# Zeros through TensorE before the first tokens, and own tokens by quarters of the contraction

**Profiler page.** The page is one execution under the profiler, slowest core; times in us unless marked ns, Lnnn a source line. Parts: engine busy times, 40 slices in busy tenths (PEclk is TensorE's granted clock), DMA queues, the critical chain, the costliest instruction groups (busy, mean ns, idle before and its releaser), DMA issues.

```text
span 931.0 us, 15584 instructions; the slowest of 8 cores (929.3 to 931.0 us)
## 1 busy us (share of the span) xinstructions
PE 895.5 (96%) x5814; PEld 501.5 (54%) x5904; DVE 464.9 (50%) x670; ACT 371.3 (40%) x546; POOL 74.1 (8%) x86
## 2 busy tenths in 40 slices
PE   4999999999999999999999999999999999999995
PEld 2786765558585876455544444444444444444442
DVE  3233446645465544754575455544833333333686
ACT  0103348752556235856652222222322222222575
POOL 5000000000000000000000000000000000000266
PEclk9999999999999999999999999999999999999998
DMA  9996112111200212111222122112195222200384
GB/s 127 159 162 97 24 24 35 24 24 24 47 13 1 47 24 35 24 23 24 47 43 48 26 43 46 26 38 40 24 200 156 37 38 40 40 1 1 104 282 181
DMA packets 21674, 55.83 MB, mean 60 GB/s; under 512 B 1760, under 2 KB 9952, under 8 KB 21216
## 3 DMA queue, kind: packets, MB, share of 16 engines
q0 software_dynamic: 16560, 36.97, 25.1%
q1 hardware_dynamic: 4752, 17.33, 5.4%
q10 hardware_dynamic: 288, 0.52, 0.1%
HBM read 83.39 MB, written 8.39 MB: 99 GB/s over the span
## 4 chain that ended last, share of the span: by engine, by line
PE 92%; ACT 2%; issue 2%; DMA 1%; DVE 1%; POOL 0%; DVEq 0%; ACTq 0%; POOLq 0%
PE pp L434 85%; PE pp L661 4%; PE pp L633 3%; DMA xO<-xo 1%; ACT PT L639 1%; ACT Uacc L690 1%; DVE ys L854 0%; ACT rz L692 0%; DVE PT L648 0%; DVE ob L892 0%; ACT junk L871 0%; ACT KT L499 0%; DVE Uacc L680 0%; DVE sd L861 0%; DVE ob L912 0%
## 5 line engine op out<-in xcount | busy, mean ns | idle before, releaser
L434 PE MATMUL pp<-xO,wr 128*128 128x512 bf16 x2363 | 530.3, 379 | 5.5 <-issue 2.2
L434 PEld LDWEIGHTS pp<-xO,wr 128*128 128x128 bf16 x2432 | 234.9, 98 | 280.2 <-issue 3.2
L639 ACT ACTIVATE PT<-pp 128x1024 bf16<-128x1024 f32 x96 | 93.1, 1021 | 96.1 <-PE pp L633 96.0
L434 PE MATMUL pp<-wr,xO 128*128 128x256 bf16 x768 | 89.1, 277 | 13.9 <-DMA xO<-xo 12.8
L479 DVE CAST V<-pp 128x512 bf16<-128x512 f32 (+1 forms) x74 | 48.4, 655 | 90.2 <-PE pp L434 90.1
L434 PEld LDWEIGHTS pp<-wr,xO 128*128 128x128 bf16 x768 | 81.3, 120 | 20.8 <-issue 15.0
L345 POOL DMA_DIRECT2D wr<-ws x54 | 28.8, 534 | 754.5 <-PE pp L434 596.3
L682 DVE TENSOR_TENSOR Uacc<-Uacc,pp 128x512 f32<-128x512 f32 x64 | 53.4, 871 | 66.4 <-PE pp L661 62.8
L827 DVE TENSOR_TENSOR mS<-pp,gcS 128x512 f32<-128x512 f32 x32 | 22.1, 692 | 116.8 <-PE pp L434 116.8
L648 DVE TENSOR_TENSOR PT<-PT,mk_bf 128x1024 bf16<-128x1024 bf16 x96 | 65.3, 691 | 24.5 <-ACT PT L639 22.1
L499 ACT ACTIVATE KT<-pp 128x512 bf16<-128x512 f32 x72 | 40.9, 582 | 76.9 <-PE pp L434 76.8
(11 more groups left out here) (58 smaller groups left out, 660.7 us busy)
## 6 DMA issues: line engine op xcount, KB each, us to landing
wr<-ws POOLq DMA_DIRECT2D x42, 512.0 KB, 6.0
xt<-xtok SPq DMA_DIRECT2D x16, 512.0 KB, 6.9
out<-ob SPq DMA_DIRECT2D x15, 512.0 KB, 3.0
xH<-xh POOLq DMA_DIRECT2D x4, 1024.0 KB, 57.4
wr<-ws POOLq DMA_DIRECT2D x8, 384.0 KB, 5.9
xO<-xo POOLq DMA_DIRECT2D x4, 512.0 KB, 17.1
xO<-xo POOLq DMA_DIRECT2D x2, 1024.0 KB, 33.5
wo<-wo POOLq DMA_DIRECT2D x2, 1024.0 KB, 20.7
```

Of the source, the lines that this page charges most:

```text
L434: inst = e.matmul(ps[bank][:, c0:c0 + n], lhs[k], rhs[k], start=(k == 0), stop=(k == len(lhs) - 1))
L639: S.add("act", lambda e: e.activation(out=PT[h][:, :], in_=pp[h][:, :], func=AF.Exp), writes=[("PT", h)], banks=[2 * h, 2 * h + 1])
```

**Starting point.**

| | us |
|---|---|
| median of 3 runs | 931.87 (931.48 to 932.05) |
| the profiled execution | 932.53 |
| its span, slowest core | 931.0 |
| TensorE busy with products | 895.5 (96%) |
| VectorE busy | 464.9 (50%) |
| ScalarE busy | 371.3 (40%) |

**Task.**

```python
proj = jnp.einsum('bsd,de->bse', x, w_in)            # d_model 1024, tokens 16384
q, k, v, g_att, h_c, b_c, c_c, g_conv, gate_logits = jnp.split(proj, idx, axis=-1)
for gi, (window, dilation) in enumerate(((128, 1), (512, 4), (2048, 16))):
    o, l = dilated_window_attention(q[:, :, gi], k[:, :, gi], v[:, :, gi], window, dilation)
...
y_att = jnp.einsum('bse,ed->bsd', att * jax.nn.silu(g_att), w_att_out)
conv = causal_short_conv(c_c * h_c, conv_w)
y_conv = jnp.einsum('bse,ed->bsd', (b_c * conv) * jax.nn.silu(g_conv), w_conv_out)
merged = g_c * y_conv + g_a * y_att
out = jnp.einsum('bsd,de->bse', merged, w_o)
return layer_norm(DN_ALPHA * x + out, ln_g, ln_b)
```

**Modification.** All four pieces of own tokens are loaded in quarters of the contraction (two steps of 128 rows each). The weights of K and Q of dilation 4 come between the second and third quarter of the first piece, those of V of dilation 1 behind all own tokens. For each piece, four jobs of V of dilation 4 (a block each) and the K and Q jobs hold six banks open and take the quarters in turn; for the first piece the V jobs take two quarters before K and Q start. V of dilation 1 is computed after all four pieces. VectorE first sets a part of `QT` to zero, and TensorE multiplies it with itself 26 times, 512 columns each, into bank 7, before anything else.

```diff
+        XPARTS = 4
+        for w in range(4):
+            S.parts[("xO", w)] = [("xO", w, q) for q in range(XPARTS)]
...
         S.add("sp", lambda e: [e.dma_start(out=cst[:], in_=cst_d[:, :])], writes=["cst"], dma="cst")
+        for w in range(4):
+            for q in range(XPARTS):
+                if w == 0 and q % 2 == 0:
+                    load_next()
+                load_x(True, w, q)
         load_next()
-        load_x(True, 0, 0)
-        load_x(True, 0, 1)
-        load_next()
-        load_next()
-        load_x(True, 1, 0)
-        load_x(True, 1, 1)
-        load_x(True, 2)
-        load_x(True, 3)
         load_next()
         load_x(False, 3)
...
+        S.add("dve", lambda e: e.memset(QT[0][:, 0:512], 0.0), writes=[("QT", 0, 0)])
...
+        S.add("pe", lambda e: [e.matmul(ps[7][:, :], QT[0][:, 0:128], QT[0][:, 0:512], start=True, stop=True) for _ in range(26)][-1],
+              reads=[("QT", 0, 0)], banks=[7])
...
         for w in range(4):
             pairs = [p4[2 * (w + 1) + i] for i in range(2)]
             kq = [k_job(0, 1 + w), q_job(0, w)]
-            rest = [v_job(0, 0, p1[1 + 2 * w + i]) for i in range(2)]
-            if w < 2:
-                first = [v_job(0, 1, (blk,)) for p in pairs for blk in p]
-                first, rest = (first, kq + rest) if w == 0 else (first + kq, rest)
-                for half in range(2):
-                    for j in first:
-                        j.matmuls(half)
-                        if half:
+            vs = [v_job(0, 1, (blk,)) for p in pairs for blk in p]
+            stages = [(vs, (0, 1)), (kq, (0, 1)), (vs + kq, (2, 3))] if w == 0 else [(vs + kq, range(XPARTS))]
+            for jobs, qs in stages:
+                for q in qs:
+                    for j in jobs:
+                        j.matmuls(q)
+                        if q == XPARTS - 1:
                             j.finish()
-            else:
-                rest = [v_job(0, 1, p) for p in pairs] + kq + rest
-            for j in rest:
-                j()
+        run(v_jobs(0, 0, p1[1:9]))
```

More of the change, by code:

```diff
@@ L290, in build @@
         esems = {e: es.enter_context(nc.semaphore("sem_" + e)) for e in Sched.ENGS}
-        dsems = [es.enter_context(nc.semaphore(f"dsem{i}")) for i in range(40)]
+        dsems = [es.enter_context(nc.semaphore(f"dsem{i}")) for i in range(56)]
         S = Sched(nc, esems, dsems)
-        n_xO = [("xOa", 0), ("xOb", 0), ("xOa", 1), ("xOb", 1), ("xO", 2), ("xO", 3)]
+        XPARTS = 4
+        for w in range(4):
+            S.parts[("xO", w)] = [("xO", w, q) for q in range(XPARTS)]
+        n_xO = [n for w in range(4) for n in S.parts[("xO", w)]]
         n_xH = [("xH", w) for w in range(4)]
@@ L332, in uses_of @@
             if u[0] == "v":
-                return len(vpairs(u[2])) + (4 if u[1:] == (0, 1) else 0)
+                return len(vpairs(u[2])) + (8 if u[1:] == (0, 1) else 0)
             if u[0] == "qk":
@@ L387, in vpairs, with load_x @@
             return [(b, b + 1) for b in range(0, NBLK[g], 2)]
-        for w in range(2):
-            S.parts[("xO", w)] = [("xOa", w), ("xOb", w)]
-        def load_x(own, i, half=None):
+        def load_x(own, i, q=None):
             t, src, nm = (xO, xo_d, "xO") if own else (xH, xh_d, "xH")
-            k0, nk = (0, 8) if half is None else (4 * half, 4)
-            if half is not None:
-                nm += "ab"[half]
+            nk = 8 if q is None else 8 // XPARTS
+            k0, name, sem = (0, (nm, i), f"{nm}{i}") if q is None else (nk * q, (nm, i, q), f"{nm}{i}_{q}")
             S.add("pool", lambda e: [e.dma_start(out=t[:, i, k0:k0 + nk, :],
                                                  in_=src[i][:, 512 * k0:512 * (k0 + nk)].rearrange("p (k c) -> p k c", c=512))],
-                  writes=[(nm, i)], dma=f"{nm}{i}")
+                  writes=[name], dma=sem)
         S.add("sp", lambda e: [e.dma_start(out=cst[:], in_=cst_d[:, :])], writes=["cst"], dma="cst")
-        load_next()
-        load_x(True, 0, 0)
-        load_x(True, 0, 1)
-        load_next()
-        load_next()
-        load_x(True, 1, 0)
-        load_x(True, 1, 1)
-        load_x(True, 2)
-        load_x(True, 3)
+        for w in range(4):
[3 more added lines that the diff above has]
+                load_x(True, w, q)
+        load_next()
         load_next()
@@ L436, in proj @@
             S.add("pe", fn, reads=list(reads), banks=[bank])
-        ALLK, XH, XPART = range(8), (range(0, 4), range(4, 8)), ("xOa", "xOb")
         class Proj:
@@ L443, in __init__, with matmuls @@
                 self.cost, self.unit, self.parts, self.evict, self.bank = cost, unit, parts, evict, None
-            def matmuls(self, half=None):
+            def matmuls(self, part=None):
                 if self.bank is None:
                     self.bank = next_bank()
-                ks = ALLK if half is None else XH[half]
+                n = 8 // XPARTS
+                ks = range(8) if part is None else range(n * part, n * (part + 1))
                 _, wres = weight(self.unit, 256)
                 for lhs, rhs, n, c0, pieces in self.parts():
-                    if half is not None:
-                        pieces = [(XPART[half], w) for _, w in pieces]
+                    if part is not None:
+                        pieces = [(nm, w, part) for nm, w in pieces]
                     proj(self.bank, lhs, rhs, n, c0=c0, reads=[wres] + pieces, ks=ks)
```

**Predicted.** TensorE's own work was taken to bound the first 75 us; gains of 0.9, 1.14 and some 0.15 us, at most 2.2, less 0.6 for waits, gave 930.2 us, range 929.0 to 931.9.

**After the run.** The kernel needs nearly the same time, 0.40% more.

The changed kernel takes 935.55 us where the kernel before takes 931.78 in the same set of runs: a ratio of 1.0040, 95% interval 1.0029 to 1.0052. It is slower; I had forecast 930.2. Two of the eight executions after and one of the eight before were in the chip's slow state; the ratio leaves them out, and without them the medians are 935.29 and 931.69 us.

A forecast was written before the change was run, and what follows sets the result against it.

The forecast's parts named there:

- the sum: First 75 us: 0.9 us, 1.14 us and some 0.15 us of gain, at most 2.2, less 0.6 for waits.
- the pace of the landings: Loading of own tokens: a quarter lands about every 1.65 us, its products take about 1.75, so they run neck and neck.
- small waits: TensorE between quarters of tokens: waits of 0.1 to 0.4 us may come back; part of the 0.6 us taken off.
- every later piece land 512 KB sooner: Token transfers after the first piece: each lands 512 KB sooner, which should remove the 1.14 us stop.
- bound by its own work: TensorE in the first 75 us: once data is there, its products set the time; from 16.37 us one rest of 1.14 us.
- Weights of V of dilation 1 last: Loaded behind all own tokens, they may land just when wanted; counted with small waits in the 0.6 us taken off.
- strongest way to a slower kernel: Until about 16.2 us only 16 short products are ready: clock drops, next products at half speed, costing 2.7 us, time 932.6.
- the 0.9 us that I counted as gain: Start of TensorE's work: the second 16 products at full speed, 2.74 - 16 x 0.114 = 0.9 us saved.
- The stop of 1.14 us: TensorE's one long rest after 16.37 us, taken for the third token piece landing late; all of it booked as gain.
- the ceiling of 2.2 us: The most the change could save in the first 75 us, before 0.6 us is taken off.

**Why the prediction was wrong.**

**The main cause.** The kernel became slower (935.55 us after 931.78) because own tokens come in 16 transfers of 256 KB instead of 6 of 512 and 1024 KB. With nothing but the transfers of the changed kernel joined to 8 of 512 KB it took 932.59 us, 1.0006 of the kernel before (0.9996 to 1.0016); with nothing but the small transfers put into the kernel before, that one took 935.19 (932.12 without them). The loss has two parts, both from the transfers. The first 5.77 MB land at 45.5 us instead of 42.5 in the mean of the cores, which puts the start of the attention off by 2.1 us; and GpSimd's drain at the end of the program, the last thing to end, takes 0.08 us more for each further transfer that GpSimd issued: it ends 6.22 instead of 5.40 us behind GpSimd's last addition, with 77 transfers instead of 67.

**Where the sum failed: the pace of the landings.** I took a quarter of a piece of tokens (256 KB) to land every 1.65 us against 1.75 us of products, from the landings of 512 KB pieces, and took off 0.6 us for small waits. (The median times from issue to landing that I named for it give no pace by themselves.) The products were right (1.74 us a quarter). The pace is right for 512 KB transfers: with own tokens in 8 of them the last three pieces of tokens land from 19.1 to 38.9 us, 1.65 us a quarter. In transfers of 256 KB they land from 19.5 to 42.0 us, 1.88 a quarter: longer than the products. Over 12 quarters these 0.22 us are 2.7 us. I had every later piece land 512 KB sooner, since the weights of V of dilation 1 go behind the tokens; with 512 KB transfers the fourth piece did land 3.7 us sooner than before the change (38.9 us after 42.5), with 256 KB ones only 0.5 (42.0). So TensorE, which I had bound by its own work, waits for transfers. I carried a pace from one size of transfer to another by bytes alone. The queue's bytes did keep their pace (0.142 MB a us until the landing before, 0.143 after, in the mean of the cores); what grew is the lead of the DMA engines that run ahead, from 0.29 to 0.72 MB at the landing of the same bytes, and with it the time between the first and the last of the 16 marks that the trace keeps for that landing (as many as there are DMA engines), from 3.1 to 7.3 us. With 512 KB transfers these are 0.30 MB and 2.2 us.

**Weights of V of dilation 1 last.** I wrote that they may land just when they are wanted. They did, or later: on the slowest core TensorE waited 1.51 us for them, and the chain of waits goes through that transfer. But this order is not what costs. With these weights loaded early again and the small transfers kept, the time was 935.41 us: the attention started 1.05 us sooner in the mean (78.81 us), and on the slowest core TensorE then waited 1.0 us for the halo (the left neighbour's tokens), which came late too.

**The clock.** As the strongest way to a slower kernel I had named that the clock drops again while TensorE waits for the second weights (those of K and Q), at a price of 2.7 us (and a time of 932.6; 930.2 + 2.7 is 932.9). It did happen: at 12.9 to 17.3 us the granted clock fell from 2.4 to 1.2 GHz on all 8 cores, after TensorE had mostly waited since the zeros ended, and the first 8 products of K and Q took 3.57 us on the slowest core. But it isn't why the time rose. With more products of zeros those products took 1.89 us on every core and the kernel 936.02; with tokens in 512 KB transfers it took 932.38 with more zeros and 932.59 without. Those products stand before the last part of the first piece of tokens, which lands at 18 to 20.5 us whether the clock fell or not. For a like reason the first products' slowness before the change was mostly hidden: the 0.9 us that I counted as gain, the second 16 products at full speed, were not on the path of every core, since on seven of eight TensorE then waited 0.2 to 1.4 us for the weights of K and Q.

**The stop of 1.14 us.** Before the change TensorE rested for 1.14 us at 36.8 us, on core 0, the slowest core of the page; I took it for the third piece of tokens landing late and booked it as gain. The reading was right (that piece landed at 37.55 us there, at 34.5 to 36.2 on the others), but the stop was that core's alone: the other seven had no wait over 0.25 us between 20 us and the attention. Core 0 started the attention at 78.9 us, the others at 77.2 to 78.3. Read on any other core, the ceiling of 2.2 us would have been about 1.

**The end.** The 0.8 us of the drain were not in my sum at all. They show on every core as 852.9 instead of 852.1 us from the start of the attention to the end.

What stays open: why 256 KB transfers let the DMA engines drift further apart than 512 KB ones do. The packets are the same (1 KB for tokens, 4 KB for weights) but for 16 of 4 bytes that each transfer adds, and no trace tells which engine is which. Nor was the change tried without its zeros; the small transfers alone, without zeros, brought 3.1 us of the 3.8.

**What to carry to other kernels.**

The time at which a transfer lands in a full queue was not bytes over bandwidth here: the DMA engines drift, and 256 KB transfers made the drift larger than 512 KB ones, so split a load no finer than its consumer gains from, and size the pace from transfers of the size you will issue. Before you book a stop as gain, look whether the other cores have it; and when products wait for data behind them anyway, a faster clock in front of them only makes the wait longer. Count also what is paid at the end for each transfer that GpSimd issues (0.08 us here).

**What the runs showed of the hardware that I had not expected.**

- GpSimd's drain at the end of the program, from the end of its last addition, takes 5.40, 5.56 and 6.22 us with 67, 69 and 77 transfers issued by it in the whole program: 0.08 us each, though the last of them landed some 125 us before. The number of semaphores set aside had no part in it (56 with the 5.56 and the 6.22 us); those in use grow with the transfers, and no run parts the two.
- With tokens in 256 KB transfers 0.72 MB of later data had moved when the last of the first 5.77 MB landed, with 512 KB ones 0.30 MB, at the same 0.142 to 0.143 MB a us (means of 8 cores). The 16 marks that the trace keeps for that landing, as many as there are DMA engines, were spread over 7.3 and 2.2 us.
- 26 products of zeros, 8 us long, did not keep the clock up over the waits that followed: TensorE then made 16 short products between waits of up to 3.0 us, and the granted clock was down at 1.2 GHz by 17.3 us on every core. With 38 and 6 more it stayed at 2.4 GHz over that stretch on all eight.
